# Re-ordering the attention group loop: scores after the turn, gate products beside the compressed scores, GpSimd's short work moved to VectorE

### What is the reference?

```python
h = rmsnorm(x, g_pre_mix[l])
z = h @ w_in[l]
q_nsa, kv_nsa, g_nsa, qkv_ml, if_ml, o_ml, q_mem, g_merge = jnp.split(z, offsets, axis=-1)
...
o_cmp, p_cmp = nsa_compressed(q, kv[:, :, 0], kv[:, :, 1], ...)
top_i, top_ok = nsa_select(p_cmp, S)
o_slc = nsa_selected(q, kv[:, :, 2], kv[:, :, 3], top_i, top_ok)
o_win = nsa_window(q, kv[:, :, 4], kv[:, :, 5])
gb = jax.nn.sigmoid(g_nsa.reshape(B, S, NSA_GROUPS, NSA_HPG, 3))
y_nsa = (gb[..., 0:1] * o_cmp + gb[..., 1:2] * o_slc + gb[..., 2:3] * o_win).reshape(B, S, NSA_Q)
...
gm = jax.nn.sigmoid(g_merge.reshape(B, S, N_BRANCH, D_MODEL))
```

### Which lines change?

In step q the scores of item q, not q+1, are made after the turn of item q-2, and VectorE's order is normalise q-1, low part of q-2, mask q. There are four probability buffers, not five, and two staging buffers for gate tiles, not one. One gate product follows each of the 16 compressed scores, the items get 6, 6, 5 or 4 gate products by block, and what is left (17) comes behind the last item. The high part of the next group's first gate weights is taken after the loop over items. Three small operations of GpSimd (two splits of values, the scaling of the compressed probabilities) go to VectorE, and GpSimd's low parts, made in pieces of 256 columns, become one instruction each.

```diff
--- before.py
+++ after.py
@@ -122,11 +122,11 @@
 
 GATE_BANK = (4, 0)
 GATE_TILES = 6
-GATE_ITEM = [9, 9] + [6] * 15 + [7] * 4 + [8]
+GATE_CMP = 1
+GATE_ITEM = [(6, 6, 5, 4)[_qb] for _qb, _, _ in ITEMS] + [3, 3]
 GATE_EVAC = {}
-for _m in range(5):
-    GATE_EVAC[min(_q for _q in range(NI + 2) if sum(GATE_ITEM[0:_q + 1]) >= 3 * KT * (_m + 1))] = _m
-N_PROB = 5
+for _m in range(4):
+    GATE_EVAC[min(_q for _q in range(NI + 2) if 4 * TT * GATE_CMP + sum(GATE_ITEM[0:_q + 1]) >= 3 * KT * (_m + 1))] = _m
 CMP_S_BANK = (1, 5)
 ML_TURN_BANK = (4, 0, 6, 7)
 HALF = KT * P
@@ -218,7 +218,7 @@
 
 
 
-NSA_PER = 49
+NSA_PER = 52
 
 
 class Chain:
@@ -418,7 +418,7 @@
         k_st = [[at(f"k_{name}_{part}_twice", [P, T], WK + (30 + 4 * b + 2 * i) * KB, F32R)
                  for i, part in enumerate(("high", "low"))] for b, name in enumerate(("sel", "win"))]
         v_hl = [at(f"v_{name}_parts", [P, TT, 2 * DH], WK + (8 + 2 * b) * KB, F32R) for b, name in enumerate(("sel", "win"))]
-        prob = [at(f"prob{i}", [P, T], WK + ((12 + 2 * i) if i < 4 else 42) * KB) for i in range(N_PROB)]
+        prob = [at(f"prob{i}", [P, T], WK + (12 + 2 * i) * KB) for i in range(4)]
         probT = [at(f"probT_{part}", [P, 2, T], WK + (20 + 4 * i) * KB, F32R) for i, part in enumerate(("high", "low"))]
         p_c = at("p_cmp", [P, TT, HPG, NC], WK + 28 * KB)
         kc_st = [at(f"k_cmp_{part}", [P, NCP], WK + 38 * KB + 128 * i, F32R) for i, part in enumerate(("high", "low"))]
@@ -432,7 +432,7 @@
         psum_row = nst[:, 96:128]
         prec = nst[:, 128:160]
         cg = nst[:, 160:192]
-        gt_stage = at("gate_stage", [P, T], WK + 40 * KB)
+        gt_stage = [at(f"gate_stage{i}", [P, T], WK + (40 + 2 * i) * KB) for i in range(2)]
 
         y_part = at("y_other_half", [P, 2, P], WK + 44 * KB)
         y_sum = at("y_sum", [P, 2, P], WK + 45 * KB)
@@ -568,8 +568,6 @@
         c_p = sem("c_prob_ready")
         q_read = sem("q_group_read")
         v_high = sem("v_group_high")
-        v_low = sem("v_group_low")
-        c_gain = sem("cmp_gain_ready")
         vc_ready = sem("v_cmp_group_ready")
         s_s = sem("scores_ready")
         s_m = sem("scores_masked")
@@ -1078,7 +1076,7 @@
                     br, qb, hh = STEPS[i]
                     n = P * (qb + 1)
                     act.wait_ge(s_m, g * NS + (i + 1))
-                    nc.scalar.activation(prob[i % N_PROB][:, 0:n], prob[i % N_PROB][:, 0:n], ACT.Exp, bias=nmax[:, i:i + 1], scale=-1.0,
+                    nc.scalar.activation(prob[i % 4][:, 0:n], prob[i % 4][:, 0:n], ACT.Exp, bias=nmax[:, i:i + 1], scale=-1.0,
                                          accum_out=psum_row[:, i:i + 1]).then_inc(s_e, 1)
 
                 def high_of_turned(q):
@@ -1107,14 +1105,14 @@
                     else:
                         act.wait_ge(w_used, g * 4 + (U_NSA + GATE_UNIT[m] + 1))
 
-                    act.wait_ge(gt_stored[(m - 1) % 2], g * 48 + 16 * ((m + 1) // 2 + 1))
-                    nc.scalar.activation(gt_stage[:, :], bank[GATE_BANK[m % 2]][:, :], ACT.Copy).then_inc(gt_copied, 1)
+                    act.wait_ge(gt_stored[m % 2], g * 48 + 16 * (m // 2 + 1))
+                    nc.scalar.activation(gt_stage[m % 2][:, :], bank[GATE_BANK[m % 2]][:, :], ACT.Copy).then_inc(gt_copied, 1)
                     act.wait_ge(gt_copied, g * GATE_TILES + (m + 3))
                     act.dma_start(g_scratch[bass.ds(g * GATE_TILES + m, 1), :, :].rearrange("a p n -> p (a n)"),
-                                  gt_stage[:, :]).then_inc(gt_stored[m % 2], 16)
-
-                for q in range(NI + 2):
-                    if q >= 2:
+                                  gt_stage[m % 2][:, :]).then_inc(gt_stored[m % 2], 16)
+
+                for q in range(NI + 3):
+                    if 2 <= q < NI + 2:
                         high_of_turned(q - 2)
                     if q < NI and ITEMS[q][1] != CMP:
                         exp_step(STEP_OF[q])
@@ -1122,17 +1120,16 @@
                     if q == 1:
                         act.wait_ge(c_sh, g + 1)
                         nc.scalar.activation(p_c[:, :, :, :], p_c[:, :, :, :], ACT.Exp, scale=DH ** -0.5).then_inc(c_e, 1)
+                    if q >= 3 and ITEMS[q - 3][1] == CMP:
+                        copy_other_half(q - 3)
                     if q in GATE_EVAC:
                         gate_evac(GATE_EVAC[q])
                         if GATE_EVAC[q] == 1:
                             high_in_loop(g * 2 + (U_NSA // 2 + 1), 0, 0, HALF)
                         if GATE_EVAC[q] == 3:
                             high_in_loop(g * 2 + (U_NSA // 2 + 1), 1, 1, HALF)
-                        if GATE_EVAC[q] == 4:
-                            high_in_loop(g * 2 + (U_NSA // 2 + 2), 0, 0)
-                    if q >= 3 and ITEMS[q - 3][1] == CMP:
-                        copy_other_half(q - 3)
-                copy_other_half(NI - 1)
+                high_in_loop(g * 2 + (U_NSA // 2 + 2), 0, 0)
+                gate_evac(4)
                 gate_evac(5)
 
 
@@ -1414,9 +1411,7 @@
             def low_in_loop(u, s, n=UNIT):
 
                 pool.wait_ge(w_hi_ready, u + 1)
-                for c in range(0, n, UC):
-                    ins = nc.gpsimd.tensor_tensor(w_lo[s][:, c:c + UC], raw[s][:, c:c + UC], w_hi[s][:, c:c + UC].bitcast(F32), ALU.subtract)
-                ins.then_inc(w_lo_ready, 1)
+                nc.gpsimd.tensor_tensor(w_lo[s][:, 0:n], raw[s][:, 0:n], w_hi[s][:, 0:n].bitcast(F32), ALU.subtract).then_inc(w_lo_ready, 1)
 
             def low(u):
 
@@ -1425,16 +1420,8 @@
                 nc.gpsimd.tensor_tensor(w_lo[d][:, :], raw[u % 2][:, :], w_hi[d][:, :].bitcast(F32), ALU.subtract).then_inc(w_lo_ready, 1)
 
             pool.wait_ge(w_lo_ready, NFIX + 1)
-            pc3 = p_c[:, :, :, :].rearrange("p q h n -> p (q h) n")
             with pool.Fori(0, GROUPS) as g:
-                for br in range(2):
-                    pool.wait_ge(v_high, g * 2 + (br + 1))
-                    nc.gpsimd.tensor_tensor(v_hl[br][:, :, DH:P], v_sw[br][:, :, bass.ds(g * DH, DH)], v_hl[br][:, :, 0:DH].bitcast(F32),
-                                            ALU.subtract).then_inc(v_low, 1)
                 for n in range(4):
-                    if n == 1:
-                        pool.wait_ge(c_gain, g + 1)
-                        nc.gpsimd.tensor_tensor(pc3, pc3, cg_c.unsqueeze(2).to_broadcast([P, 16, NC]), ALU.mult).then_inc(c_p, 1)
                     low_in_loop(g * 4 + (U_NSA + 1 + n), (n + 1) % 2, HALF if n in (1, 2) else UNIT)
             pool.wait_ge(band_ready, 4)
             pool.wait_ge(w_lo_ready, U_POOL + 1)
@@ -1763,6 +1750,7 @@
                         ins = stacked(bank[CMP_S_BANK[hh % 2]][:, c:c + NCP], hh, qb, [kc_st[0][:, :], kc_st[1][:, :]])
                         if qb == TT - 1 and hh == HPG - 1:
                             ins.then_inc(c_s, 1)
+                        gates(GATE_CMP)
                 pe.wait_ge(kd_landed, g * 128 + 128)
                 pe.wait_ge(evac_act, NFIX)
                 pe.wait_ge(evac_dve, DVE_EVACS[NFIX])
@@ -1786,7 +1774,7 @@
                         i = STEP_OF[q] + h
                         pe.wait_ge(s_n, g * NS + (i + 1))
                         for kb in range(qb + 1):
-                            ins = nc.tensor.transpose(bank[5 + h][:, kb * P:(kb + 1) * P], prob[i % N_PROB][:, kb * P:(kb + 1) * P], ident)
+                            ins = nc.tensor.transpose(bank[5 + h][:, kb * P:(kb + 1) * P], prob[i % 4][:, kb * P:(kb + 1) * P], ident)
                         ins.then_inc(s_t, 1)
 
                 def weigh(q):
@@ -1803,22 +1791,16 @@
                             nc.tensor.matmul(out_[:, 2 * P * pr:2 * P * (pr + 1)], v_hl[br][:, kb, :], probT[part][:, :, kb * P:(kb + 1) * P],
                                              start=br == 0 and pr == 0 and kb == 0 and part == 0, stop=False)
 
-                def scores_of(q):
-                    if q < NI and ITEMS[q][1] != CMP:
-                        scores(STEP_OF[q])
-                        scores(STEP_OF[q] + 1)
-
-                scores_of(0)
                 for q in range(NI + 2):
                     if q == 2:
                         pe.wait_ge(m_lo_s, 4)
                     if q >= 2:
                         turn(q - 2)
-                    scores_of(q + 1)
+                    if q < NI and ITEMS[q][1] != CMP:
+                        scores(STEP_OF[q])
+                        scores(STEP_OF[q] + 1)
                     gates(GATE_ITEM[q])
                     if q >= 2:
-                        if q - 2 in (0, 2):
-                            pe.wait_ge(v_low, g * 2 + (q - 2) // 2 + 1)
                         if ITEMS[q - 2][1:] == (0, 0) and ITEMS[q - 2][0] < TT - 2:
                             pe.wait_ge(y_split, g * TT + (TT - ITEMS[q - 2][0]))
                         weigh(q - 2)
@@ -2404,7 +2386,16 @@
```

(37 more changed lines are left out.)

### What did one profiled run look like?

The page is one execution under the profiler, slowest core; times in us unless marked ns, Lnnn a source line. Parts: engine busy times, 40 slices in busy tenths (PEclk is TensorE's granted clock), DMA queues, the critical chain, the costliest instruction groups (busy, mean ns, idle before and its releaser), DMA issues.

```text
span 2843.9 us, 41346 instructions
## 1 busy us (share of the span) xinstructions
PE 2756.7 (97%) x16318; PEld 2421.5 (85%) x16318; DVE 2074.1 (73%) x3097; ACT 1194.7 (42%) x1739; POOL 86.9 (3%) x114
## 2 busy tenths in 40 slices
PE   7999898899999999999999999999999999999998
PEld 7888777777888989889898899987999888789897
DVE  4456567676658969589695797875978588669794
ACT  4333455555333434334343444332434357524342
POOL 0000022221000000000000000000000000000000
PEclk9999999999999999999999999999999999999999
DMA  7223313222533332323333233332332343123332
GB/s 221 89 78 104 111 53 93 78 93 84 171 119 104 112 111 95 128 75 115 108 97 98 81 107 109 97 98 91 101 116 93 109 174 121 60 74 104 108 100 74
DMA packets 262207, 295.51 MB, mean 104 GB/s; under 512 B 6210, under 2 KB 248018, under 8 KB 259342
## 3 DMA queue, kind: packets, MB, share of 16 engines
q1 hardware_dynamic: 257008, 281.53, 30.6%
q10 hardware_dynamic: 5022, 11.57, 1.1%
HBM read 276.30 MB, written 16.78 MB: 103 GB/s over the span
## 4 chain that ended last, share of the span: by engine, by line
PE 86%; DVE 8%; issue 3%; ACT 2%; ACTq 0%; DVEq 0%; DMA 0%; SPq 0%
PE bank L1461 14%; PE bank L1462 14%; PE bank L1463 14%; PE bank L1898 8%; PE bank L1896 8%; PE bank L1897 8%; PE bank L1735 3%; PE bank L2059 1%; PE bank L1476 1%; PE bank L1477 1%; PE bank L1478 1%; PE bank L1803 1%; PE bank L1754 1%; DVE probT_low L2451 1%; PE bank L1489 1%
## 5 line engine op out<-in xcount | busy, mean ns | idle before, releaser
L2154 DVE TENSOR_TENSOR w_lo<-w_raw,w_hi 128x2048 fp32r<-128x2048 f32 (+2 forms) x140 | 306.3, 2190 | 139.0 <-ACT w_hi L847 134.1
L847 ACT ACTIVATE w_hi<-w_raw 128x2048 fp32r<-128x2048 f32 (+2 forms) x134 | 243.0, 1820 | 240.9 <-PE bank L1463 162.2
L1461 PE MATMUL bank<-hid_hi,w_hi 128*128 128x512 f32 x880 | 343.0, 390 | 0.0
L1462 PE MATMUL bank<-hid_lo,w_hi 128*128 128x512 f32 x880 | 342.5, 389 | 0.0
L1463 PE MATMUL bank<-hid_hi,w_lo 128*128 128x512 f32 x880 | 342.4, 389 | 0.0
L1461 PE MATMUL bank<-h_hi,w_hi 128*128 128x512 f32 x752 | 298.8, 397 | 3.4 <-DVE w_lo L2154 1.7
L1462 PE MATMUL bank<-h_lo,w_hi 128*128 128x512 f32 x752 | 293.1, 390 | 0.0
L1463 PE MATMUL bank<-h_hi,w_lo 128*128 128x512 f32 x752 | 293.0, 390 | 0.0
L1463 PEld LDWEIGHTS bank<-hid_hi,w_lo 128*128 128x128 f32 x880 | 165.2, 188 | 34.5
L1461 PEld LDWEIGHTS bank<-hid_hi,w_hi 128*128 128x128 f32 x880 | 165.2, 188 | 34.0
L1462 PEld LDWEIGHTS bank<-hid_lo,w_hi 128*128 128x128 f32 x880 | 165.2, 188 | 33.6
(11 more groups left out here) (479 smaller groups left out, 7060.6 us busy)
## 6 DMA issues: line engine op xcount, KB each, us to landing
w_raw<-in_ffn_w_in_dram SPq DMA_DIRECT2D x88, 1024.0 KB, 5.1
w_raw<-in_ffn_w_out_dram SPq DMA_DIRECT2D x32, 1024.0 KB, 5.0
w_raw<-in_w_in_dram SPq DMA_DIRECT2D x28, 1024.0 KB, 5.2
w_raw<-in_w_ffn_in_dram SPq DMA_DIRECT2D x22, 1024.0 KB, 5.1
w_raw<-in_ffn_w_out_dram SPq DMA_DIRECT2D x16, 768.0 KB, 4.3
w_raw<-in_conv_w_pw_dram SPq DMA_DIRECT2D x12, 1024.0 KB, 6.3
phase_taps<-in_conv_dw_phases_dram SPq DMA_DIRECT2D x10, 1152.0 KB, 7.7
w_raw<-in_w_ffn_down_dram SPq DMA_DIRECT2D x8, 1024.0 KB, 5.0
```

The source lines that it names most:

```text
L847: nc.scalar.activation(w_hi[SLOT[u]][:, 0:n], raw[s][:, 0:n], ACT.Copy).then_inc(w_hi_ready, 1)
L1461: nc.tensor.matmul(bank[b][:, 0:n], wh, xh, start=first, stop=False)
L1462: nc.tensor.matmul(bank[b][:, 0:n], wh, xl, start=False, stop=False)
L2154: v.tensor_tensor(w_lo[slot][:, 0:n], raw[s][:, 0:n], w_hi[slot][:, 0:n].bitcast(F32), ALU.subtract).then_inc(w_lo_ready, 1)
```

### What were the times without the change?

| | |
|---|---|
| time, median of 3 | 2848.45 us (2845.7 to 2855.44) |
| profiled execution | 2845.7 us, span 2843.9 us |
| PE busy | 2756.7 us, 97% |
| PEld busy | 2421.5 us, 85% |
| DVE busy | 2074.1 us, 73% |
| ACT busy | 1194.7 us, 42% |
| POOL busy | 86.9 us, 3% |
| chain that ended last | PE 86%, DVE 8%, issue 3%, ACT 2% |

### What happened to the run time?

Slower: a run takes 3.2% more time than it did.

The changed kernel takes 2942.20 us, median of 4 runs (2941.58 to 2943.60), against 2851.94 us before (median of 4, 2845.7 to 2856.19). The ratio is 1.0319, with a 95% interval of 1.0295 to 1.0342: 90 us slower. The profiled execution has a span of 2943.2 us.

What follows compares the result with a forecast made beforehand. The prediction took an item's round trip through four engines and the group hand-over, more than TensorE's rate, as the bound. A 43 us loss less 12 us credit gave +31 us, 2880 us, with 2838 to 2920 us 8 times in 10.

Steps and rivals of the forecast that it cites:

- Late weights at the hand-over: Group hand-over: next gate weights ready some 7.7 us after the last weighing; with first start and last group, 43 us lost.
- The credit between the items: Items: 33 products leaving and turns not waiting for a fresh normalise give back 3 us a group, 12 us in all.
- the wait for the exp: VectorE between items: normalising q-1 right after masking it waits for an exp of 0.71 us.
- The undivided GpSimd instruction: Group loop: GpSimd holds VectorE up for 4.51 us, some 3 us for each of four a group; up to 2920 us.
- The other side: Group loop: last 17 products cover the weights' chain, clock stays up, item waits go; about 2825 us; chance of faster 0.14.

### Why the prediction had the direction and one term right, and the size wrong

**The cause of the 90 us.** Two losses in the group loop add up. The hand-over between groups grew from 5.8 to 19.4 us, and with the hand-over put back (no gate products among the compressed scores, the high part of the next weights taken early) the kernel took 2888.0 us, 54 us less. The item stretch grew from 79.4 to 89.7 us, and with the old item order (scores one item ahead on TensorE, and mask, low part, normalise on VectorE) put back it took 2897.5 us, 45 us less. With GpSimd's instructions in pieces again it took 2941.8 us, the same. The three small operations moved to VectorE were not taken back by themselves; the two losses together already give 99 us, 9 more than was lost, and what makes the 9 us is open.

**Late weights at the hand-over: the mechanism right, the size too small.** The prediction priced the hand-overs at 43 us in all, and putting the old one back gave 54 us. It had the low part of the next gate weights ready 7.7 us behind the last weighing and VectorE's start 11 us later than before. The trace shows 7.9 us and 13.6 us later. Its own terms do not give the 11 us: 7.7 us for the weights and 7.2 us for 16 pairs of score and product, less the 5.8 us that the hand-over took before, are 9 us. The difference of some 4.5 us to the trace is TensorE's clock: its pause of 3.4 us is followed by 13 us at 1.2 GHz (469.7 to 483.1 us, 512-column matmuls 0.43 us apart instead of 0.23), where the prediction priced all 16 pairs at full spacing. With the high part of the weights and one tile's copy alone moved back, the pause is gone and the compressed scores run at full clock, the hand-over takes 12.8 us, and the kernel 2921.9 us.

**The credit between the items: wrong, and the step that failed.** The prediction gave back 3 us a group, 12 us in all, for 33 gate products that leave the items and for turns that no longer wait for a fresh normalise. The item stretch grew by 10.3 us a group instead, so this term was off by 13 us a group, about 53 us of the 62 us between 2880 and 2942 us. Two things were wrong in it. First, TensorE's products are not what an item waits for: with the 33 products back among the items and the weights' high part early, the stretch was 89.5 us, against 89.7 us in the changed kernel and 92.5 us with that high part early alone. Second, the wait for the exp was named but taken as smaller than the gain. One gain did come: TensorE's wait for a normalise went from 10.2 us to 0.3 us over the four turns. The waits behind it grew by far more. VectorE waits 7.1 us a group for the exp of a mask just made and 4.8 us for the other half of a block's output, and its wait for turned high parts rose from 3.9 to 10.5 us, while TensorE waits in turn for VectorE's low parts (16.8 us instead of 4.4). The old item order brought the stretch back to 78.7 us and these waits of VectorE over the four turns from 94.6 to 23.7 us (22.3 us before), and that shows the order as their cause.

**VectorE's and TensorE's orders are one schedule.** The old VectorE order put back alone (mask, low part, normalise) saved 6 us, the scores made one item ahead alone cost 53 us, both together saved 45 us. Where the mask comes first on VectorE, its scores must have been made in the step before; where scores are made ahead, the mask that frees their bank must come first. The prediction put one net credit on the new orders and did not see this.

**The undivided GpSimd instruction: real, but no cause.** The prediction named it as a way to a larger loss, 3 us for each of four in a group. An instruction of 2.46 us did hold up a pair of VectorE's scalings of a probability tile (2.83 us; 1.22 us beside pieces, 0.75 us beside none). Yet with pieces the kernel takes 2941.8 us, the same: two of the four instructions lie in the hand-over, where VectorE mostly waits, and there pieces are the slower ones (5.51 instead of 4.53 us); the item stretch became 1.9 us shorter and the hand-over 1.9 us longer. The Trainium skill, page "SBUF — State Buffer", section "Who interferes with whom", counts such scalings among the VectorE instructions that can enter a two-port mode, and says that in this mode VectorE contends with GpSimd: whichever issues first has the shared ports for its whole instruction, and the other is blocked. The trace agrees: the pair's time went with the length of the GpSimd instruction, from 2.83 us to 1.22 us beside pieces.

**The other side: wrong.** The way to a faster kernel needed the 17 products behind the last item to cover the weights' chain and the clock to stay up. The products end about 4.4 us behind the last weighing, the chain 7.9 us behind it, and the clock fell behind the pause. The waits between items did not go; TensorE's for low parts grew from 4.4 to 16.8 us a group.

### What carries over to other kernels?

In a loop that several engines pass items through, ask of each operation of each engine how long ago its input was made, and price the waits that a new order makes; here 33 matmuls taken out of a turn saved nothing, since other waits set the pace. Change the order on two engines that feed each other together or not at all: here one half alone gave 6 us or lost 53 us where both gave 45 us. At the boundary of a loop, list the chain that leads to the next turn's first matmul and start it while there is still other work. Here a pause of 3.4 us was paid once as the wait and again, with some 4.5 us, in the half clock behind it. Starting the chain early has a price too: the 1.91 us of ScalarE stood in the way of the last item, and the item stretch grew by 2.8 us.

### What was not expected of the hardware?

After a pause of 3.4 us TensorE's clock fell to 1.2 GHz only when it was at work again (at about 469.7 us, 1.9 us into the compressed scores), and stayed there for 13 us although TensorE had no idle time in them (busy 5.00 of 5.00 us from 475 to 480 us). At the next hand-over the clock fell inside the pause, at about 575.7 us, and stayed at 1.2 GHz through the compressed scores (granted clock 0.50 from 577 to 592 us). Without the pause the same mix of 32-column and 512-column matmuls ran at 2.4 GHz in all three hand-overs (granted clock 1.00). In the kernel before, with TensorE busy without a gap since 440 us, the clock also fell at this place, at 446.4 us, behind 3.4 us of 32-column matmuls alone, and came back at 453.1 us. So a pause is not the only thing here that was followed by half clock.
